# Two heads' keys in one copy and one move, queries spread among them, and the MLP's first two norms started inside the last attention block

### What is the reference?

```python
# per layer, D_MODEL = 1024, T = 256 + 2048, 8 attention heads of 64 + 32 (rotary)
hx = modulate(rmsnorm(x, norm_mix), sh1, sc1)            # hc likewise for the context
q = rmsnorm(cq) @ w_uq          # per head: 64 plain + 32 rotary
k, v = split(rmsnorm(ckv) @ w_ukv)                       # per head: 64 key + 64 value
s = (q_nope . k_nope + rope(q_pe) . rope(k_pe)) * 96**-0.5   # k_pe is shared by all heads
mla = softmax(s) @ v
x = x + g1 * (concat([retention, mla, pool]) @ w_out)
x = x + g2 * (square(relu(modulate(rmsnorm(x, norm_mlp), sh2, sc2) @ w_ff1)) @ w_ff2)
```

### What does the change do?

A key bank is now copied whole (128 partitions) into the even head's tile, and a DMA inside SBUF moves partitions 64 to 128 of that tile to partitions 0 to 64 of the odd head's tile; the rotary keys are moved into the odd tile then, and into the even tile after that move has landed. The list of steps goes by head pair instead of by block, with one query step after every third key or value step, and the copying engine is chosen by the columns each has been given so far. The query rotation's buffer `qpe` gets a place of its own instead of one over the rotary keys, and the ring of query tiles has 11 places instead of 12. In the attention's last block VectorE squares the first two blocks of the MLP, TensorE sums them and ScalarE takes their roots; the first block's scalings stand between the residual updates of the last block, and the second block's norm is finished at the MLP's beginning instead of in its first round.

```diff
 def q_early(l):
-    return [q_steps(0), q_steps(1)[:6]] if l == 0 else [q_steps(1)]
+    return q_steps(0) + [st for st in q_steps(1) if st[0] == "qa" or st[2] == 0] if l == 0 else q_steps(1)
 def att_steps(l):
...
                     side[at] = st
+            else:
+                for c in range(8):
+                    side[22 + c // 2] = side.get(22 + c // 2, []) + [("nsq", 0, c)]
+                    side[30 + c] = [("nsq", 1, c)]
+                side.update({28: ("nsum", 0), 29: ("nroot", 0), 40: ("nsum", 1), 41: ("nroot", 1)})
         else:
-            side = {4: ("qn", 1, 2), 5: ("tr", 0, 0), 6: ("qn", 1, 3), 7: ("tr", 0, 1)}
+            side = {2: ("qn", 1, 1), 4: ("qn", 1, 2), 5: ("tr", 0, 0), 6: ("qn", 1, 3), 7: ("tr", 0, 1)}
         for ji, job in enumerate((bi, h, g) for h in range(8) for g in range(ng)):
...
             if ji in side:
-                out.append(side[ji])
+                out += side[ji] if isinstance(side[ji], list) else [side[ji]]
     last = order[-1]
-    out += [("wa", last, 0), ("wa", last, 1)]
+    out += [("wa", last, 0), ("wa", last, 1), ("np", 0), ("np", 1)]
     pv(pend.pop(0))
...
     out += [("wa", last, 3), ("wa", last, 4), ("tr", last, 3)]
-    out += [("wb", last, oc) for oc in range(5)]
-    return out + [("w", last, 5), ("norm",), ("w", last, 6), ("w", last, 7)]
+    for oc in range(6):
+        out += [("wb" if oc < 5 else "w", last, oc), ("np", oc + 2)]
+    return out + [("w", last, 6), ("w", last, 7)]
 def build_nc():
...
-    QRING = 12
+    QRING = 11
     ar.off = base
...
     ckvn = ar.alloc("ckvn", [128, T], BF16)
-    qpe = ar.alloc("qpe", [128, 2, 512], BF16, off=base + 16384)
     kpe96 = ar.alloc("kpe96", [128, T], BF16)
...
     rden = ar.alloc("rden", [128, 2, 4], F32)
+    qpe = ar.alloc("qpe", [128, 2, 512], BF16)
...
     def sp_att(sp, l):
+
         sp_angles(sp, l, "q", 1)
-        for h in range(8):
-            sp.dma_start(out=kTm[64:96, h, :], in_=kpe96[64:96, :]).then_inc(*kpe_in.tick(l, h))
+        def rotary(h, i):
+            sp.dma_start(out=kTm[64:96, h, :], in_=kpe96[64:96, :]).then_inc(*kpe_in.tick(l, i))
+
+        for j in range(5):
+            if j < 4:
+                for i in k_tiles(l, j):
+                    sp.wait_ge(*kv_out(l, i))
+                sp.dma_start(out=kTm[0:64, 2 * j + 1, :], in_=kTm[64:128, 2 * j, :]).then_inc(*k2_in[j].tick(l))
+                rotary(2 * j + 1, max(2 * j - 1, 0))
+            if j:
+                sp.wait_ge(*k2_in[j - 1].at(l))
+                rotary(2 * j - 2, min(2 * j, 7))
         sp_angles(sp, l, "q", 2)
...
     def kv_list(l):
-        ks = [("k", j, bi) for bi in range(5) for j in range(4)]
-        vs = [("v", kt, None) for kt in range(NT)]
+        out = []
+        todo = [("k", j, bi) for j in range(4) for bi in range(5)] + [("v", kt, None) for kt in range(NT)]
         qs = q_early(l)
-        return ks[:12] + qs[0] + ks[12:] + (qs[1] if len(qs) > 1 else []) + vs
+        for i, st in enumerate(todo):
+            out.append(st)
+            if i >= 4 and (i - 4) % 3 == 0 and qs:
+                out.append(qs.pop(0))
+        assert not qs
+        return out
     def kv_engine(l, i):
-        return sum(1 for what in kv_list(l)[:i] if what[0] in "kv") % 3 > 0
+        cols = [0, 0]
+        for what, j, *rest in kv_list(l)[:i + 1]:
+            n = 512 if what == "v" else BLK[rest[0] if what == "k" else j][1]
+            e = int(cols[1] <= cols[0]) if what in ("k", "v") else 0
+            cols[e] += 2 * n if what == "qn" or what == "qa" and rest[1] else n
+        return e
+
+    def k_tiles(l, j):
+
+        return [i for i, st in enumerate(kv_list(l)) if st[:2] == ("k", j)]
     def q_key(st):
...
                 t0, n = BLK[rest[0]]
-                act.activation(out=kTm[0:64, 2 * j, t0:t0 + n], in_=bank(i % 8, 0, 64, 0, n), func=AF.Copy)
-                act.activation(out=kTm[0:64, 2 * j + 1, t0:t0 + n], in_=bank(i % 8, 64, 128, 0, n),
+                act.activation(out=kTm[:, 2 * j, t0:t0 + n], in_=bank(i % 8, 0, 128, 0, n),
                                func=AF.Copy).then_inc(*kv_act.tick(l, i))
...
     def dve_kv(dve, l):
-        first = True
         for i, (what, j, *rest) in enumerate(kv_list(l)):
             if what in ("qa", "qn"):
-                if first:
-                    dve.wait_ge(*kpe_in.at(l, 7))
-                    first = False
                 dve_q(dve, l, (what, j, *rest), i % 8)
...
                 t0, n = BLK[rest[0]]
-                dve.tensor_copy(out=kTm[0:64, 2 * j, t0:t0 + n], in_=bank(i % 8, 0, 64, 0, n))
-                dve.tensor_copy(out=kTm[0:64, 2 * j + 1, t0:t0 + n],
-                                in_=bank(i % 8, 64, 128, 0, n)).then_inc(*kv_dve.tick(l, i))
+                dve.tensor_copy(out=kTm[:, 2 * j, t0:t0 + n],
+                                in_=bank(i % 8, 0, 128, 0, n)).then_inc(*kv_dve.tick(l, i))
             else:
...
-    def side_key(st):
-
-        return q_key(st) if st[0] in ("qa", "qn") else ("x", *st[1:]) if st[0] == "w" else st
+    def side_free(l, st):
+
+        if st[0] == "nsum":
+            return ln_done.at(*ahead(l, st[1]))
+        return at_dve.at(l, *(q_key(st) if st[0] in ("qa", "qn") else ("x", *st[1:]) if st[0] == "w" else st))
     def pe_att(pe, l):
...
         pe.wait_ge(*ones_set.at(l))
+        for j in range(4):
+            pe.wait_ge(*k2_in[j].at(l))
         pe.wait_ge(*kpe_in.at(l, 7))
...
         for st in att_steps(l):
-            if st[0] in ("qa", "qn", "tr") or st[0] == "w" and st[1] != order[-1]:
+            if st[0] in ("qa", "qn", "tr", "nsum") or st[0] == "w" and st[1] != order[-1]:
                 if side:
-                    pe.wait_ge(*at_dve.at(l, *side_key(side)))
+                    pe.wait_ge(*side_free(l, side))
                 side = st
...
                     ins.then_inc(*side_pe.tick(l, "w", bi, oc))
-            elif st[0] == "norm":
-                pe_norm_block(pe, ahead(l, 0))
+            elif st[0] == "nsum":
+                pe_norm_block(pe, ahead(l, st[1]))
     def act_att(act, l):
...
                                scale=SCALE_MLA).then_inc(*p_done.tick(l, bi, h, g))
-        act.wait_ge(*at_dve.at(l, "qn", qorder(l)[-1], 3))
-        act_norm_squares(act, ahead(l, 0))
-        act_norm_root(act, ahead(l, 0))
+            elif st[0] == "nroot":
+                act_norm_root(act, ahead(l, st[1]))
         act_norm_shift(act, ahead(l, 0))
     def dve_att(dve, l):
...
                 xupdate(dve, l, 2, oc, bi, LAST_W[oc] if bi == order[-1] else 7).then_inc(*at_dve.tick(l, "x", bi, oc))
-            elif st[0] == "norm":
-                dve_norm_block(dve, ahead(l, 0))
+            elif st[0] == "nsq":
+                bi = ahead(l, st[1])[2]
+                if st[2] == 0:
+                    dve.wait_ge(*(ss_done.at(*ahead(l, 0)) if st[1] else at_dve.at(l, "qn", order[-1], 3)))
+                    dve.wait_ge(*at_dve.at(l, "x", bi, 7))
+                ins = dve.tensor_tensor(out=m_sq[:, st[2], 0:BLK[bi][1]], in0=xblk(st[2], bi), in1=xblk(st[2], bi), op=ALU.mult)
+                if st[2] == 7:
+                    ins.then_inc(*sqv_done.tick(l, st[1]))
+            elif st[0] == "np":
+                dve_norm_block(dve, ahead(l, 0), (st[1],))
     def mlp_jobs(l):
...
             return n_sq, n_rs[i], n_tf, 7
-        return m_sq, m_rs[i], m_tf, 0 if key in (ahead(0, 0), ahead(1, 0)) else 7
+        return m_sq, m_rs[i], m_tf, 7
     def pe_norm_block(pe, key):
...
         sq, _, _, b = norm_bufs(key)
-        pe.wait_ge(*sq_done.at(*key))
+        l = key[0]
+        early = [ahead(l, 0), ahead(l, 1)] if l < 2 else []
+        pe.wait_ge(*(sqv_done.at(l, early.index(key)) if key in early else sq_done.at(*key)))
         if norm_prev(key):
...
                     pe.wait_ge(*h_done.at(l, 1, bi, 7))
+                if k == 1:
+                    pe.wait_ge(*at_dve.at(l, "x", last, 7))
                 for f in range(4):
...
                     u += 1
-                    if f == 1 and ahead(l, k + 1):
-                        if k == 0:
-                            pe.wait_ge(*at_dve.at(l, "x", last, 7))
+                    if f == 1 and k and ahead(l, k + 1):
                         pe_norm_block(pe, ahead(l, k + 1))
...
     def act_mlp(act, l):
         jobs = mlp_jobs(l)
-        act_norm_squares(act, ahead(l, 1))
+        act_norm_shift(act, ahead(l, 1))
         for k in range(len(jobs) + 2):
-            key = ahead(l, k + 1)
+            key = ahead(l, k + 1) if k else None
             if k < len(jobs):
...
     def dve_mlp(dve, l):
...
         dve.wait_ge(*mod_set.at(l, 5))
+        dve_norm_block(dve, ahead(l, 1))
         for k in range(len(jobs) + 2):
...
                                       op=ALU.mult).then_inc(*h1_done.tick(l, g, bi, f))
-                    if f and ahead(l, k + 1):
+                    if f and k and ahead(l, k + 1):
```

(6 more changed lines are left out.)

### What does the profiler show before the change?

How to read it: one execution, slowest core, us unless ns; L and a number is a source line. 1 busy time by engine, 2 the same in 40 slices (tenths; PEclk the granted TensorE clock), 3 DMA queues, 4 the chain that set the end, 5 groups by cost and what they waited for, 6 DMA issues and landing times.

```text
span 2282.7 us, 42055 instructions; the slowest of 8 cores (2271.5 to 2282.7 us)
## 1 busy us (share of the span) xinstructions
PE 2013.5 (88%) x15126; PEld 1051.8 (46%) x15126; DVE 1234.8 (54%) x2054; ACT 1080.3 (47%) x1213; POOL 72.2 (3%) x123
## 2 busy tenths in 40 slices
PE   0688896999979999999995989879999799999996
PEld 0344553555544555555542545435555344444442
DVE  1577545333236666566665687333332476666667
ACT  1633236999986111111145232479999731111123
POOL 0010100000000000000000000000000000000000
PEclk9899997999999999999997999979999899999998
DMA  9322862000234443335020015210010412222004
GB/s 198 124 38 41 134 111 56 16 7 4 41 44 69 75 75 53 55 56 103 14 29 8 20 29 83 64 27 16 6 31 14 74 28 44 40 38 37 1 1 147
DMA packets 82182, 117.08 MB, mean 51 GB/s; under 512 B 5792, under 2 KB 42272, under 8 KB 81984
## 3 DMA queue, kind: packets, MB, share of 16 engines
q0 software_dynamic: 57536, 74.32, 21.2%
q1 hardware_dynamic: 24448, 40.08, 6.1%
HBM read 175.60 MB, written 8.39 MB: 81 GB/s over the span
## 4 chain that ended last, share of the span: by engine, by line
PE 58%; ACT 22%; DVE 8%; issue 7%; DMA 4%; SPq 0%; ACTq 0%; DVEq 0%; POOL 0%; POOLq 0%
PE psum L1793 20%; PE psum L1811 19%; ACT PT L1592 17%; DMA wada<-w_ada 4%; PE psum L1137 3%; PE psum L828 2%; PE psum L1529 2%; PE psum L1709 2%; DVE tmpf L1768 2%; ACT H L1745 2%; PE psum L616 2%; PE psum L1233 2%; PE psum L1572 1%; ACT sq L1723 1%; PE psum L1545 1%
## 5 line engine op out<-in xcount | busy, mean ns | idle before, releaser
L361 DVE SCALAR_TENSOR_TENSOR X<-psum,modT,X 128x512 f32<-128x512 f32 (+1 forms) x720 | 497.2, 717 | 130.5 <-PE psum L1572 81.9
L1592 ACT ACTIVATE PT<-psum 128x1536 bf16<-128x1536 f32 (+1 forms) x392 | 526.9, 1472 | 20.1 <-PE psum L1529 13.5
L1793 PE MATMUL psum<-H,W 128*128 128x512 bf16 (+1 forms) x2304 | 493.0, 373 | 29.5 <-ACT H L1745 29.5
L1811 PE MATMUL psum<-h,W 128*128 128x512 bf16 (+1 forms) x2304 | 488.0, 370 | 15.7 <-DVE X L361 8.7
L1833 ACT ACTIVATE rl<-psum 128x512 f32<-128x512 f32 (+1 forms) x288 | 164.4, 573 | 662.9 <-PE psum L1793 652.7
L1793 PEld LDWEIGHTS psum<-H,W 128*128 128x128 bf16 x2304 | 227.2, 99 | 281.6 <-issue 44.8
L1865 DVE TENSOR_TENSOR h<-rl 128x512 bf16<-128x512 f32 (+1 forms) x288 | 189.6, 662 | 308.2 <-ACT rl L1833 308.2
L1811 PEld LDWEIGHTS psum<-h,W 128*128 128x128 bf16 x2304 | 225.8, 98 | 265.7 <-issue 24.9
L1529 PE MATMUL psum<-qTh,kTm 96*128 96x512 bf16 (+1 forms) x1168 | 319.6, 382 | 29.5 <-ACT PT L1592 22.1
L1545 PEld LDWEIGHTS psum<-vaug,PT 128*128 128x128 bf16 x4640 | 191.7, 98 | 107.6 <-issue 27.8
L1545 PE MATMUL psum<-vaug,PT 128*128 128x66 bf16 x4640 | 206.3, 194 | 2.9 <-DVE mixt L1619 0.4
(11 more groups left out here) (162 smaller groups left out, 1478.6 us busy)
## 6 DMA issues: line engine op xcount, KB each, us to landing
W<-w_ff POOLq DMA_DIRECT2D x32, 1024.0 KB, 13.4
wada<-w_ada POOLq DMA_DIRECT2D x12, 2048.0 KB, 28.2
X<-xT SPq DMA_DIRECT2D x4, 2048.0 KB, 22.0
rq<-ropeM SPq DMA_DIRECT2D x16, 512.0 KB, 5.4
outT<-ost SPq DMA_DIRECT2D x32, 256.0 KB, 2.3
rope<-ropeR SPq DMA_DIRECT2D x12, 512.0 KB, 4.1
kTm<-kpe SPq DMA_DIRECT2D x16, 144.0 KB, 6.0
Wvf<-w_in_ext SPq DMA_DIRECT2D x2, 1024.0 KB, 8.1
```

The costliest lines, as they stand in the source:

```text
L361: return dve.scalar_tensor_tensor(out=xblk(oc, bi), in0=bank(b, 0, 128, 0, n), scalar=mod(l, gvi, oc, int(bi == 0)), in1=xblk(oc, bi), op0 ...
L1592: act.activation(out=PT[c % 3][:, :].rearrange("p (a i) -> p a i", a=3)[:, 0:nt, 0:n], in_=scores_at(c % 2, nt, n), func=AF.Exp, scale=SCA ...
L1793: ins = pe.matmul(bank(u % 6, 0, 128, 0, n), W1[g % 3][:, c, f * 128:(f + 1) * 128], H[:, c, t0:t0 + n], start=c == 0, stop=c == 7)
L1811: ins = pe.matmul(bank(u % 6, 0, 128, 0, n), W2[g % 3][:, f, oc * 128:(oc + 1) * 128], h1[(k - 1) % 2][:, f, 0:n], start=f == 0, stop=f == 3)
```

### How long did it take before?

| what | us |
|---|---|
| time, median of 3 runs | 2298.07 (2281.3 to 2338.34) |
| profiled execution, its own time | 2284.22 |
| profiled execution, span of the slowest core | 2282.7 (8 cores: 2271.5 to 2282.7) |
| mean granted TensorE clock, that core | 0.958 of full speed |
| TensorE / VectorE / ScalarE busy | 2013.5 (88%) / 1234.8 (54%) / 1080.3 (47%) |
| share of the chain that ended last | PE 58%, ACT 22%, DVE 8%, issue 7%, DMA 4% |

### What was predicted before the run?

ScalarE's successive exponentials bound attention; around it, PSUM copies on VectorE and ScalarE, then FF1's wait for normed blocks. 6 + 8 + 9 + 12 - 4 = 31 us off some 2283, near 2253 us; range 2236 to 2280.

### Did it help?

The edit saved 1.0% of the run time.

The kernel went from 2298.07 us (median of 5 runs, 2281.3 at the lowest) to 2260.77 us (median of 5, 2258.5 at the lowest); the ratio is 0.990, with a 95% interval of 0.9877 to 0.9923. Some executions are disturbed, with one die at a lower clock; the ratio leaves them out. The profiled execution took 2258.5 us, span 2256.6 on its slowest core (core 4), mean granted clock 0.963. Averaged over the 8 cores the span fell from 2275.4 to 2254.0 us, by 21.5.

A forecast was written before the change was run, and what follows sets the result against it.

The forecast's parts named there:

- the price of that work: Last attention block: 16 squares on VectorE, two sums on TensorE, two roots on ScalarE, put at 2 us per layer.
- VectorE's squares: Last attention block: squares before a head's division can hold TensorE; in the slower case they stall the exponentials, 2295 us.
- the roots: Two roots on ScalarE inside the last attention block lengthen the chain itself; counted within the 2 us per layer.
- The copies: Key copies out of PSUM: 40 half-height at 0.56 us (ScalarE) and 0.61 us (VectorE) become 20 whole ones.
- What they bought: Stage before attention: about 5.7 us from copies, VectorE's 6.6 us wait gone, less give-backs: 6 us layer 0, 8 us layer 1.
- block 1's rotation waiting for block 0's query moves: Layer 0 before attention: query moves queue behind odd heads' key and rotary moves; given back within the 6 us estimate.
- The delay by the serial moves: Slower case: key and query moves end later than the copies replaced, delaying first scores several us per layer; 2295 us.
- The MLP's start: After each attention: second block's FF1 starts near 676 and 1798 us, 9 and 12 us earlier.
- the later norms keep their cadence: In the MLP, norms after the second block's were to keep their cadence; no size given.

### Why was the prediction right, with a gain forecast ten microseconds too large?

The kernel became 1.0% faster (0.9877 to 0.9923), 21.5 us by the mean of the core spans, where 31 us were forecast, and its median of 2260.8 us lay in the range of 2236 to 2280. The main cause: the key and query half takes 12.0 us off when done alone, the norm half 10.2 us when done alone, and together 21.5. The norm half's earlier MLP start is worth 22.4 us when done alone, but its work inside the attention costs 12.5 of that; in the full change the stretches behind the attentions are 23.5 us shorter and the attentions 14.1 longer.

The term that was mis-sized most is the price of that work, put at 2 us per layer: it measured 6.7 and 7.4, of which 5.3 and 7.2 with the norm half alone. First to last exponential grew from 276.2 to 282.9 us in layer 0 and from 264.5 to 271.9 in layer 1. With the norm half alone it grew as far within about 1.5 us (281.5 and 271.7), with the key half alone hardly (277.8 and 264.8), so the norm work is the cause. The trace of layer 1 itemises it on ScalarE of core 4: waits of 1.36 and 1.53 us because eight sum matmuls (1.67 us for the seven recorded) stand ahead of the next scores, twice 1.31 us for a root's logarithm and exponential between two exponentials of the attention, and 0.40 and 0.24 us because the scores after them ran at a lower clock: 6.2 us of the 7.4 that the eight cores grew by on average. In layer 0 the same items come to 4.9 of 6.7 us, and 1.6 more come with the key half alone. That the sums' share is real was shown by spreading them, two matmuls behind each of four score steps: attention fell by 2.1 and 2.8 us. The roots' share is read from the trace; no run took them out of the attention. VectorE's squares, which the prediction feared as holding TensorE, do not show: TensorE's waits in layer 1's last block were for ScalarE. The error was twofold. The sums were given no wait of their own, though they stand on TensorE ahead of the scores that feed the exponentials. And 2 us did not cover even the roots, which were named as lengthening the chain: in the trace of the kernel before, core 5, the two instructions of one root for 512 columns took 0.70 and 0.64 us, so two roots are 2.7.

```profile
1783.31 0.70 ACT rs L1733
...
1784.09 0.64 ACT rs L1735
```

The Trainium skill (Perfetto Trace Analysis, Tensor Engine Instruction) calls ScalarE's and VectorE's queues strictly first in, first out. The trace agrees as far as it goes: the root's two instructions ran at their place in the program, between two exponentials, which lie 1.31 us further apart for them.

The copies were priced well: 20 whole copies at 0.55 and 0.65 us replaced 40 halves at 0.56 and 0.61. What they bought was mis-sized in layer 0: 6 us forecast, 2.5 measured; in layer 1 8 forecast, 10.3 measured. That the two together came near, 12.8 us for 14, is luck: the two errors have opposite signs. In layer 0 the mechanism was named, block 1's rotation waiting for block 0's query moves behind the key moves, but its price was not worked out: VectorE idles 10.7 us there, and TensorE and ScalarE with it. With a buffer for block 0's rotary queries of its own, layer 0's stage fell from 30.2 to 20.5 us and the kernel to 0.9858 of the one before. In layer 1, which has no earlier query block, nothing of that kind waits; what its stage gained beyond 8 us was not itemised. The delay by the serial moves, the way to slower that the prediction feared, thus showed in layer 0 alone, as that wait: it left 2.5 us of a gain that is 12.2 with the separate buffer.

The MLP's start was sized about right: the second block's first MLP matmuls (FF1) 9 and 12 us earlier was forecast, and the stretch behind the last exponential became 11.8 and 11.7 us shorter (the 11.8 is good to some 3 us, since kernels with the same norm work differ by that much there). The starts by the clock, 676 and 1798 us, assumed an attention that ends nearly when it did; in layer 0 it was 678.5, and in layer 1 near 1782 (an estimate: 32 of the 47 matmuls that follow 1773.6 without a wait are the first block's), since what the earlier stages saved comes off that clock too. That the later norms keep their cadence held nearly: on core 4 in layer 0, counted from the start of the layer's last exponential (651.0 before, 657.1 after), the second block's FF1 came 9.3 us earlier (681.7 and 678.5) and the fifth block's 8.4 (731.8 and 729.5).

### What carries over to other kernels?

Work moved into a stretch where one engine's chain sets the pace costs its time if it runs on that engine (here 1.31 us for a root, by the trace), and most of its time too if it runs in one piece on an engine that feeds the chain (here 1.36 and 1.53 us for sums of some 1.7): set it in small pieces between several steps, here two matmuls and not eight. Before one buffer is kept for two blocks, follow its release to the end: here it hung on moves at the end of a DMA queue, and a wait of VectorE stopped all three engines through the ring of PSUM banks. Price each half of a change by its own new waits; here the norm half, whose gain of 22.4 us had been forecast near 21, kept only 10 when done alone.

### What did the runs show of the hardware?

TensorE's clock fell inside a busy attention. In the kernel after, core 4, the views by stretch (busy us and count of PE, PEld, DVE, ACT and POOL, then granted clock, DMA share, GB/s) around the second norm of layer 1:

```profile
1748.00:1752.60 4.60, 2.78 (x44) 1.78 (x42) 1.10 (x3) 4.12 (x5) 0.00 (x0) 1.00 0.00 0
1752.60:1756.00 3.40, 3.38 (x31) 2.21 (x32) 0.82 (x2) 3.00 (x3) 0.00 (x0) 0.60 0.00 0
```

The clock went from full speed (2.4 GHz) towards its lower level (1.2 GHz), though TensorE had been busy 2.78 of the 4.6 us before, with no wait there longer than 1.5 us; three score matmuls then took 1.44 us instead of 0.81. And a copy of 128 partitions out of PSUM cost ScalarE about what one of 64 partitions did. By groups of one shape on core 4, 330 to 376 us, first before, then after:

```profile
L1454 ACT ACTIVATE kTm<-psum 64x512 bf16<-64x512 f32 x11 | 6.5, 591 | 2.4 <-PE psum L1437 2.2
L1454 ACT ACTIVATE kTm<-psum 64x256 bf16<-64x256 f32 x2 | 0.8, 378 | 4.5 <-PE psum L1437 4.5
```

```profile
L1485 ACT ACTIVATE kTm<-psum 128x512 bf16<-128x512 f32 x10 | 5.5, 602 | 1.1 <-PE psum L1468 1.1
L1485 ACT ACTIVATE kTm<-psum 128x256 bf16<-128x256 f32 x3 | 1.1, 382 | 4.4 <-PE psum L1468 4.3
```

Twice the partitions cost 1 to 2% more, twice the columns 56 to 58%.
